# ScalarE's V weight pieces between two key evacuations, and one modulation turn inside the last key unit

**Trace summary.** How to read it: one execution, slowest core, us unless ns; L and a number is a source line. 1 busy time by engine, 2 the same in 40 slices (tenths; PEclk the granted TensorE clock), 3 DMA queues, 4 the chain that set the end, 5 groups by cost and what they waited for, 6 DMA issues and landing times.

```text
span 490.3 us, 7235 instructions; the slowest of 8 cores (486.3 to 490.3 us)
## 1 busy us (share of the span) xinstructions
PE 468.2 (95%) x2974; PEld 418.1 (85%) x2974; DVE 216.4 (44%) x418; ACT 107.4 (22%) x210; POOL 55.2 (11%) x42
## 2 busy tenths in 40 slices
PE   4979899999999999999999999999999999999992
PEld 1449699988877888879999989999899999999992
DVE  2678799448951517015233333564842222211114
ACT  3602188314021000022113013101231111110000
POOL 3000002000010000109766300000000000000000
PEclk9776689999988999999999999999999999999997
DMA  8999405875282998199455547749999999970001
GB/s 233 331 337 340 156 1 112 281 215 173 82 280 70 272 345 300 35 272 337 149 149 148 158 133 178 262 119 267 293 335 326 303 340 340 315 239 1 1 1 49
DMA packets 29264, 101.50 MB, mean 207 GB/s; under 512 B 3392, under 2 KB 4560, under 8 KB 29232
## 3 DMA queue, kind: packets, MB, share of 16 engines
q1 hardware_dynamic: 27296, 98.51, 64.1%
q0 software_dynamic: 736, 2.01, 1.7%
q10 hardware_dynamic: 1200, 0.53, 0.4%
HBM read 99.90 MB, written 1.13 MB: 206 GB/s over the span
## 4 chain that ended last, share of the span: by engine, by line
PE 79%; DVE 12%; DMA 4%; ACT 2%; issue 1%; POOL 0%; DVEq 0%; POOLq 0%
PE bank L805 18%; PE bank L563 17%; PE bank L817 9%; PE bank L394 5%; PE bank L396 5%; PE bank L395 5%; PE bank L489 3%; PE bank L775 3%; PE bank L684 3%; DVE acc L1078 2%; PE bank L633 2%; PE bank L507 2%; PE bank L677 2%; DMA vec<-in_vectors 2%; DVE x L1088 1%
## 5 line engine op out<-in xcount | busy, mean ns | idle before, releaser
L394 PE MATMUL bank<-wm_hi,h 128*128 128x272 f32 (+2 forms) x136 | 47.4, 348 | 1.2 <-ACT h L847 1.2
L395 PE MATMUL bank<-wm_lo,h 128*128 128x272 f32 (+2 forms) x136 | 47.0, 345 | 0.0
L396 PE MATMUL bank<-wm_hi,h 128*128 128x272 f32 (+2 forms) x136 | 46.9, 345 | 0.0
L1078 DVE SCALAR_TENSOR_TENSOR acc<-raw,silu_c,acc 128x1024 f32<-128x1024 f32 x23 | 29.5, 1284 | 19.6 <-DMA raw<-in_w_ada 18.2
L1386 DVE TENSOR_TENSOR ab<-bank,rstd 128x149 f32<-128x149 f32 x44 | 13.5, 312 | 54.8 <-PE bank L805 54.8
L563 PE MATMUL bank<-h_own,raw_keys 128*128 128x148 f32 x240 | 31.5, 289 | 0.0
L563 PEld LDWEIGHTS bank<-h_own,raw_keys 128*128 128x128 f32 x240 | 30.7, 190 | 0.0
L394 PEld LDWEIGHTS bank<-wm_hi,h 128*128 128x128 f32 x136 | 26.7, 196 | 4.1 <-issue 1.3
L396 PEld LDWEIGHTS bank<-wm_hi,h 128*128 128x128 f32 x136 | 26.6, 196 | 2.8
L395 PEld LDWEIGHTS bank<-wm_lo,h 128*128 128x128 f32 x136 | 26.7, 196 | 2.7
L563 PE MATMUL bank<-h_own,raw 128*128 128x148 f32 x208 | 28.2, 291 | 0.0
(11 more groups left out here) (251 smaller groups left out, 812.2 us busy)
## 6 DMA issues: line engine op xcount, KB each, us to landing
raw<-in_w_stream SPq DMA_DIRECT2D x45, 512.0 KB, 11.8
raw_keys<-in_w_stream SPq DMA_DIRECT2D x39, 512.0 KB, 7.4
raw<-in_w_ada SPq DMA_DIRECT2D x26, 512.0 KB, 6.9
raw_ffn<-in_w_stream SPq DMA_DIRECT2D x18, 512.0 KB, 11.6
raw_own<-in_w_stream SPq DMA_DIRECT2D x12, 512.0 KB, 6.3
raw_late<-in_w_stream SPq DMA_DIRECT2D x12, 512.0 KB, 8.7
x<-in_xT SPq DMA_DIRECT2D x8, 512.0 KB, 11.5
ada_first<-in_w_ada SPq DMA_DIRECT2D x4, 1024.0 KB, 20.5
```

The lines of the kernel that those rows point to most:

```text
L394: pe.matmul(out, a_hi, b_hi, start=start, stop=False)
L395: pe.matmul(out, a_hi, b_lo, start=False, stop=False)
L396: return pe.matmul(out, a_lo, b_hi, start=False, stop=stop)
L1078: dve.scalar_tensor_tensor(to, raw_of(("ada", n)), silu_c[:, k:k + 1], to, ALU.mult, ALU.add).then_inc(s_ada, 1)
```

**Timings so far.**

| | us |
|---|---|
| median of 2 runs (492.56 to 493.17) | 492.86 |
| the profiled execution, its own time | 492.48 |
| its span on the slowest core (2), first to last instruction | 490.3 |
| spans of the 8 cores | 486.3 to 490.3 |

**Computes.**

```python
def block(x, mod, ...):
    shift1, scale1, gate1, shift2, scale2, gate2 = jnp.split(mod, 6, axis=-1)
    h = rms_norm(x, norm_g[0]) * (1 + scale1) + shift1
    y, C_out, n_out, m_out = parallel_mixer(h, ...)
    x = x + gate1 * rms_norm(y, norm_g[1])
    h = rms_norm(x, norm_g[2]) * (1 + scale2) + shift2
    a, b = jnp.split(h @ w_ffn_in, 2, axis=-1)
    return x + gate2 * rms_norm((silu(a) * b) @ w_ffn_out, norm_g[3]), C_out, n_out, m_out

def parallel_mixer(h, ...):
    u_f, u_p, q, k, v, o, g_pre, merge = jnp.split(h @ w_in, IN_SPLITS, axis=-1)
    # 2-D DFT of u_f, windowed means of u_p, a bidirectional mLSTM over q, k, v with
    # gates from g_pre; each projected, gated by sigmoid(merge), summed, then @ w_out

mod = silu(c) @ w_ada + b_ada        # (6 * 1024): the six modulation vectors
```

**Modification.** ScalarE: the evacuations of key unit 0 are drawn apart. After the first half's evacuation it makes the high parts of V pieces 4 and 5, then evacuates the second half, then makes V pieces 6 and 7, and the high part of key unit 3 comes last, where it stood ahead of the four pieces before. TensorE: the fourth modulation's turn moves from behind `keys(3)` to between the two halves of `keys(3)` (n = 7 is the second half of unit 3). VectorE's and SyncE's programs stay as they are.

```diff
                     t = slice(half * HALF, (half + 1) * HALF)
+                    if n == 2 * H - 1:
+                        mod_turn(3)
                     for k in range(KT):
                         m = mm3(pe, bank[6 + half], weights(hi_of, i, k), weights(lo_of, i, k), h[:, k, 0, t], h[:, k, 1, t],
                                 k == 0, k == KT - 1)
...
             for i in range(1, H):
                 keys(i)
-            mod_turn(3)
             pe.wait_ge(s_gd, GD_A)
...
-            def keys_out(i):
-
-                for half in range(2):
+            def keys_out(i, halves=range(2)):
+
+                for half in halves:
                     act.wait_ge(s_kmm, 2 * i + half + 1)
...
-            keys_out(0)
+            keys_out(0, [0])
+            act.wait_ge(s_pmm, POOL_TILES)
+            moving_high(4)
+            moving_high(5)
+            keys_out(0, [1])
+            moving_high(6)
+            moving_high(7)
             high(K0 + SPL)
-            act.wait_ge(s_pmm, POOL_TILES)
-            for n in range(4, 8):
-                moving_high(n)
             for i in range(1, H):
                 keys_out(i)
```

**After the run.** About level: a run takes 0.19% less time than it did.

The changed kernel takes 492.02 us (median of 39 runs) against 492.71 us for the kernel before (38 runs). The ratio is 0.9981, with an interval of 0.9973 to 0.9990: about 0.9 us faster, and no change by the 2% bound.

A forecast was written before the change was run, and what follows sets the result against it. VectorE's chain ending last before the fourth modulation's turn, and the low clock behind it, were taken as the bound; - 0.8 - 3.4 + 1.0 + 1.9 = - 1.3 us gave 491.2, stated as 491.1 us, range 489.0 to 493.4.

The forecast's parts named there:

- The lead of 5.4 us: VectorE's chain, from the gates on: 5.4 to 5.5 us earlier, held there by the landing of key unit 3.
- The slip of the second key evacuation: ScalarE, key unit 0's second half: evacuated about 1 us later, hidden by some 7 us of cover, costed at nothing.
- The wait isn't removed but moves and grows by 0.2 us: TensorE before the fourth modulation's turn, between unit 3's halves: 1.0 us on core 2, 2.0 us on core 1.
- The late fall goes: Transposes and pooling after the last key half: clock no longer drops to 0.50, worth 3.4 us (bounds 0 and 3.4).
- A fall inside the key unit on most of the cores that set the time: Key unit 3, at the turn's new place: low clock costing 1.9 us, between 0 and 3.4; forecast's chance 0.60.
- The sum: Whole kernel: old wait and late fall removed, new wait and key-unit fall added, - 1.3 us, so 491.2 us.
- The allowance for cores that escape: Stated time put at 491.1 us instead of 491.2, as a core or two may escape the key-unit fall.
- both places falling: Rival: clock low in key unit 3 and at transposes and pooling, + 2.1 us, 494.6 us; chance 0.08.
- No fall in either place: Rival: clock stays up in key unit 3 and at the pooling, - 3.2 us, 489.3 us; chance 0.20.
- The long wait: Rival: unit 3 lands later, so TensorE waits 3.4 us in the key unit, + 2.6 us, 495.1 us; chance 0.07.
- A wait well over 1.2 us: Sign of a wrong forecast: TensorE waiting that long at the turn's new place because key unit 3 is late.
- the bound of 0.2 us for later landings: Sync queue: key unit 3's landing delayed at most 0.2 us by earlier modulation weight requests; no delay was taken.

The follow-up runs named there:

- turn-alone kernel: Against the kernel before, only the fourth modulation's turn moved, to between the last key halves, with ScalarE's old order: one counted run of 499.5 us, no ratio.

**Why the prediction was right or wrong.**

- **The bound** (VectorE's chain ends last in this stage, the clock falls behind it): shown. With the new order and no other edit the wait was gone on every core.
- **The lead of 5.4 us**: about right. Measured from the first key evacuation to the gates on one and the same core, it is 4.6 us on core 2 (19.4 to 14.8) and 6.3 us on core 0 (20.47 to 14.13), and the chain is held by the landings, as said.
- **The slip of the second key evacuation, costed at nothing**: it cost nothing, but its size was wrong. About 1 us was set. On core 0 the evacuations stand 105.39 - 97.41 = 7.98 us apart instead of 5.59, a slip of 2.4 us, because ScalarE waits for V pieces 4 and 5 to land before it. The cover held: TensorE waits for nothing from 95 to 134 us.
- **The wait isn't removed but moves and grows by 0.2 us**: it moves, and the growth isn't shown. It is 0 to 1.5 us in one profile and 0.4 to 2.7 us in the other, where 1.0 to 2.0 was forecast for the slow cores; the mean of the eight cores is 0.8 us before, 0.4 and 1.4 us after. What failed is that the forecast tied the waits to core numbers and expected the order of cores to stay: they change with the execution, and how many wait long changes too (one with more than 1 us in the first profile, four in the second). "A stretch at 0.50 on cores 0 to 3" was wrong for the same reason.
- **The late fall goes**: right, on 16 of 16 cores of the changed kernel in two profiles. The mean core gained 2.7 us.
- **A fall inside the key unit on most of the cores that set the time**: right for the one core that set it in the first profile and for the four slowest in the second; in the first, cores 2, 4 and 7, next to the slowest, had none. A wait before the turn didn't decide it alone, as core 2's 1.5 us there brought no fall. The term was mis-sized: + 1.9 us was set, and rows show falls of 3.4 us (cost 1.7) and of 6.8 us (cost 3.4, core 0 in the first profile).
- **The sum**: - 1.3 us predicted, - 0.9 us measured (- 0.5 to - 1.3 by the interval). The stated time of 491.1 us lies 0.9 us below the measured median: 0.2 of it is the profiled execution's distance to the median of before, 0.1 the rounding down for cores that might escape, 0.4 the sum's own error, and 0.2 that the two medians of all runs differ by 0.7 us, less than the ratio says. That the sum came so near is partly luck. With core 0's wait and fall of the first profile in place of the forecast's it is - 0.8 - 3.4 + 0.8 + 3.4 = 0. The slowest span still fell by 1.1 us, from 490.3 to 489.2, as core 0 came to the turn's new place at 134.5 us and core 2 before would have come at 135.55, a spread that arises ahead of the stage and that no edit made. The allowance for cores that escape could not help, since one that doesn't is enough: over 37 executions of the changed kernel the mean of the cores was 486.5 us and the median of the slowest 489.9.
- **What no step named**: the constants. The queue was followed as far as the modulation's weights, not to the four tiles behind them. It changed nothing in this kernel, since both edits came together, but the turn in the DFT with the old order shows what it costs if ScalarE's order stays.
- **The Trainium skill's figure** of 216 ns for a 512-column matmul (TensorE: Matmul & The Clock Gate, "Back-to-back issue gap", where it is the gap of a single isolated matmul at the upper level) would have made the wait 0.4 us shorter. Key evacuations are 5.60 us apart after as before, 233 ns a matmul, so the row decides.
- **The rivals**: both places falling was seen on none of 16 cores. No fall in either place is what seven of eight cores showed in the first profile, but not the one that set the time. The long wait came true in part: 5.3 to 7.1 us in the turn-alone kernel, where the lead is absent, but also 2.0 to 2.7 us on four cores of the changed kernel timed again. "A wait well over 1.2 us" was the prediction's own sign of being wrong, and there the bound of 0.2 us for later landings didn't hold: the gates began up to 1.6 us later than on the other four cores.

**What to carry to other kernels.**

Look at the clock as well as at waits: enough narrow matmuls back to back are a gap for the clock, though the engine counts as busy. Move such a piece to where its data is surely ready and dense work stands on both sides, and far from the next narrow piece; 2.8 us later made the difference between 0.1 or 0.2% and 1%. When a program on eight cores is judged by its slowest one, an improvement of seven cores is worth nothing, so ask of each edit which core can still miss it. And when TensorE gets earlier, follow the transfer queue up to the stage in which it arrives.

**What was not expected of the hardware.**

The first step of the fifth modulation took 3.08 us instead of 0.75 us. It starts as soon as the copy of the turned columns ends, and now its weights are there already; on core 2 before, it waited 2.2 us for them and started at 147.35 us. So it meets GpSimd's addition of 2.7 us, which begins with the same transposes. VectorE's and GpSimd's rows on core 1, after:

```profile
140.61 0.23 DVE L1244 COPY acol<-bank 128x64 f32<-128x64 f32 x1 [6.24 <-PE bank L616]
140.75 3.08 DVE L1079 TENSOR_SCALAR acc<-raw,silu_c 128x1024 f32<-128x1024 f32 x1
```

```profile
140.59 2.69 POOL L1440 TENSOR_TENSOR h_own<-h 128x1184 f32<-128x1184 f32 x1 [64.30 <-PE bank L616]
```

The Trainium skill, SBUF — State Buffer, section "SBUF: two separate sides", says that the two engines share one port pair, and that of a GpSimd instruction and a VectorE instruction that needs the pair (in a 2-port mode, or with two SBUF inputs against one that reads SBUF) the one that starts first holds it throughout while the other blocks. The trace agrees: GpSimd starts first and ends at 143.28 us, 2.5 us into VectorE's step, which ends 0.55 us behind it. No run here shows which mode the step uses. It costs the end nothing: on core 0, the slowest, TensorE waits for nothing between 160 us and the end but the two norms, 1.4 and 1.0 us, as in the earlier trace rows.
